# Matrix heads: the backward pass takes the forward pass's score blocks and computes only its own off-diagonal block

## The chip, the cores and the metric

The kernel runs on one core of one Trainium2 chip. The metric is the device time of one launch in microseconds (us). Three runs of the kernel before took 728.07 to 728.33 us, median 728.32 us.

## The reference, cut to what matters

The program is one layer of a hybrid backbone, applied to 128 context tokens and to 256 latent tokens: an input projection, three groups of sequence mixers (RG-LRU, HGRN2, mLSTM), an output projection with a norm, and a mixture of sixteen experts with a norm. The change concerns the mLSTM group, the "matrix heads": four heads of 128 columns, each scanned forward and backward in time. For one direction the reference computes, chunk by chunk:

```python
D = jnp.where(causal, b[:, :, :, None, :] - b[:, :, None, :, :] + log_i[:, :, None, :, :], NEG)
inter = b + m_s[:, :, None]
m_t = jnp.maximum(inter, jnp.max(D, axis=3))
P = jnp.exp(D - m_t[:, :, :, None])
W = P * jnp.einsum('bnthd,bnshd->bntsh', q, k)
num = jnp.einsum('bntsh,bnshe->bnthe', W, v) + s_inter[..., None] * jnp.einsum('bnthd,bnhde->bnthe', q, C_s)
den = jnp.sum(W, axis=3) + s_inter * jnp.einsum('bnthd,bnhd->bnth', q, n_s)
```

The backward direction runs the same function on the flipped q, k, v with its own gates. The scores q.k depend on the pair of tokens (t, s) only, not on the direction; the weights P and the side of the causal mask do depend on it.

## The kernel before

All 384 tokens (128 context, then two blocks of 128 latent tokens) lie in one row. The kernel does not chunk by 64: for each head and direction it forms whole 128x128 blocks. I call a pair (head, direction) a pass, n = 0 to 7; h = n // 2 is the head, d = n % 2 the direction, so even n are forward and odd n backward passes. Each pass needs four score blocks: the diagonal blocks of the three token blocks and one off-diagonal block between the two latent blocks. The forward pass needs latent queries 2 against keys 1, the backward pass queries 1 against keys 2. `W_BLOCKS` (line 247) lists for each direction which columns of a 512-column tile hold which block; the three diagonal blocks have the same columns in both directions, 0, 128 and 384, and the off-diagonal block has 256 to 383.

A function `schedule` (line 100 and on) writes out by hand one list of jobs; TensorE, ScalarE and VectorE each walk through this list in the same order and do their own part of each job. Semaphore waits stand at the head of each part. The jobs of a pass are:

- `ml_rows` (TensorE, line 1489): one matmul broadcasts the row of running maxima of this head and direction to 128 partitions, into columns 0 to 383 of PSUM bank 3. It waits until ScalarE's three exponentials of the pass before have read that bank (`p_exp`).
- `ml_scores` (TensorE, line 1498): three fp32 matmuls (128, 256 and 128 columns) write the four score blocks into bank 4 for even and bank 7 for odd passes. Pass 1 waits for `yh_done`, because bank 7 still holds a tile of the HGRN2 group's output, which VectorE releases in job `yh` (line 2068). Later passes wait for `w_ready`, the product two passes before, which read the same bank.
- `ml_w`: ScalarE takes exponentials of the maxima in bank 3 (lines 1020 and 1026), GpSimd applies the causal mask (line 724), VectorE scales the queries (line 2076) and keys (line 2080) and multiplies the 512 exponentials by the 512 scores (line 2082), which is `w_ready`.
- `ml_cfin` (TensorE): the final state, one matmul of 129 columns.
- `ml_out` (TensorE, line 1520): products with the values and the initial state. It waits for `w_ready` of its own pass, and pass 0 for all of job `yh`.
- `ml_fin` (VectorE, lines 2088 to 2099): denominators, and after the odd pass the statistics of the head's layer norm.
- `ml_rstd`, `ml_norm`, `ml_T`, `ml_gate`: ScalarE's reciprocal deviation, VectorE's normalisation (line 1835), TensorE's transposes (line 1296), VectorE's gain (line 1843), each one or two passes later.

Iteration n of the loop that writes the jobs puts, in this order, rows(n+1), cfin(n), scores(n+1), w(n+1), in odd iterations from 3 on a transpose job, one 128-column unit of the input projection (`fill[n]`: go[1], go[2], go[3], mo[0] to mo[3]) and then out(n) and fin(n). A projection unit on TensorE is 24 matmuls of 384 columns. Its weights are split into a high and a low part by ScalarE (line 843) and VectorE (line 1817) some units ahead. On each engine a job that waits holds everything behind it.

After the last pass TensorE goes on with the output projection. In the trace nearly all matmuls stand on line 1214, that of a helper.

Of the kernel before, what the change touches and what calls it, by code (L numbers as in the profile page):

```python
# [29 lines left out]
ALU = mybir.AluOpType  # L30
# [3 lines left out]
P = 128  # L34
# [6 lines left out]
T = SEQ + LAT  # L41
# [61 lines left out]
def schedule():  # L103

    steps = [("cond",), ("ada_row", 0), ("rows",), ("posT",), ("ada_row", 2), ("ada_col", 0), ("ada_col", 2), ("h", 0)]
# [34 lines left out]
    for n in range(8):  # L140
        h, odd = n // 2, n % 2
        if n < 7:
            steps.append(("ml_rows", n + 1))
        steps.append(("ml_cfin", n))
        if n < 7:
            steps += [("ml_scores", n + 1), ("ml_w", n + 1)]
        if n == 7:
            steps += [("bulk", "mo"), ("ml_out", n), ("ml_fin", n)]
        if h and odd:
            steps += [("ml_T", h - 1), ("ml_gate", h - 1)]  # L150
        if h and not odd:
            steps.append(("ml_rstd", h - 1))
        if n < 7:
            steps.append(fill[n])
        if n == 1:
            steps.append(("modT",))
        if h and not odd:
            steps.append(("ml_norm", h - 1))
        if n < 7:
            steps += [("ml_out", n), ("ml_fin", n)]  # L160
    steps += [("ml_rstd", H - 1), ("bulk", "go")]
    return steps


JOBS = schedule()


# [65 lines left out]
for _job in UNIT:  # L233
# [3 lines left out]
    else:  # L237
# [9 lines left out]
W_BLOCKS = [((0, 0, P, 0), (P, P, T, 1), (3 * P, 2 * P, T, 2)),  # L247
            ((0, 0, P, 0), (P, P, 2 * P, 1), (2 * P, P, T, 2))]
# [16 lines left out]
def build(nc, a, outs):  # L265
    with ExitStack() as ctx:
# [115 lines left out]
        MQ, MK = unit(8), unit(9)  # L382
# [138 lines left out]
        def chunk(ap, c):  # L521
            return ap[:, c * T:(c + 1) * T]
# [689 lines left out]
        def _(pe):  # L1212
            def mm(out, lhsT, rhs, start=True, stop=True, open_=False):
                return pe.matmul(out, lhsT, rhs, start=start, stop=stop, skip_group_check=open_)  # L1214
# [100 lines left out]
            for job in JOBS:  # L1315
# [162 lines left out]
                elif kind == "kT":  # L1478
                    pe.wait_ge(S["s_fin_sb"], 2)
                    for x in range(H):  # L1480
                        last = pe.transpose(ps[:, 4, x * P:(x + 1) * P], chunk(MK, x)[:, 0:P], ident)
                    last.then_inc(S["kT_ready"], 1)
                elif kind == "hg_T":
                    pe.wait_ge(S["o_norm"], NT)
                    for i in (2, 0, 1):
                        for h in range(H):
                            last = pe.transpose(ps[:, 5 + i, h * P:(h + 1) * P], O_N[:, i, h, :], ident)
                        last.then_inc(S["o_T"], 1)
                elif kind == "ml_rows":
                    n = job[1]  # L1490
                    h, d = n // 2, n % 2
                    if n:
                        pe.wait_ge(S["p_exp"], 3 * n)
                    else:
                        pe.wait_ge(S["m_rows"], 2)
                    mm(ps[:, 3, 0:T], row_sel[0:64 + HR, 4 * d + h:4 * d + h + 1].broadcast_to([64 + HR, P]),
                       max_parts[0:64 + HR, :]).then_inc(S["bc_ready"], 1)
                elif kind == "ml_scores":
                    n = job[1]
                    h, d = n // 2, n % 2  # L1500
                    if n == 0:
                        pe.wait_ge(S["kT_sb"], 1)
                    elif n == 1:
                        pe.wait_ge(S["yh_done"], 1)
                    else:
                        pe.wait_ge(S["w_ready"], n - 1)
                    q, k = chunk(MQ, h), chunk(MK, h)
                    for o, t0, t1, i in W_BLOCKS[d]:
                        last = mm(ps[:, (4, 7)[n % 2], o:o + t1 - t0], k[:, i * P:(i + 1) * P], q[:, t0:t1])
                    last.then_inc(S["ml_scores"], 1)  # L1510
                elif kind == "ml_cfin":
                    n = job[1]
                    if n:
                        pe.wait_ge(S["cfin_sb"], 2 * n)
                    else:
                        pe.wait_ge(S["tok_taken"], 2 * NT)
                        pe.wait_ge(S["ones_ready"], 1)
                    pe.wait_ge(S["ke_ready"], n + 1)
                    mm(ps[:, 2, 0:P + 1], KE[:, n % 2, :], MV[:, 0, n // 2, :]).then_inc(S["cfin_ready"], 1)
                elif kind == "ml_out":  # L1520
                    n = job[1]
                    h, d, b = n // 2, n % 2, n % 2
                    if n == 0:
                        pe.wait_ge(S["c0_in"], 16)
                        pe.wait_ge(S["n0_ready"], 1)
                        pe.wait_ge(S["yh_done"], NT)
                    if n >= 2:

                        pe.wait_ge(S["h_done"], n - 1)
                    pe.wait_ge(S["qs_ready"], n + 1)  # L1530
                    pe.wait_ge(S["w_ready"], n + 1)
                    v = [MV[:, i, h, :] for i in range(NT)]
                    o = ps[:, 5 + d, 0:NT * (P + 1)].rearrange("p (i e) -> p i e", i=NT)
                    w, qs, c0 = WW[:, b, :], QS[:, b, :], C0[:, 4 * d + h, :]
                    near, far = (2, 1) if d == 0 else (1, 2)
                    mm(o[:, 0, :], w[:, 0:P], v[0])
                    mm(o[:, near, :], w[:, 2 * P:3 * P], v[far], True, False)
                    mm(o[:, near, :], (w[:, P:2 * P], w[:, 3 * P:4 * P])[near - 1], v[near], False, False)
                    mm(o[:, near, :], qs[:, (near - 1) * P:near * P], c0, False, True)
                    mm(o[:, far, :], (w[:, P:2 * P], w[:, 3 * P:4 * P])[far - 1], v[far], True, False)  # L1540
                    mm(o[:, far, :], qs[:, (far - 1) * P:far * P], c0, False, True).then_inc(S["num_ready"], 1)
                elif kind == "ml_T":
                    normed_T(job[1], bank)
                elif kind == "modT":
                    pe.wait_ge(S["mod2_ready"], 9)
                    for s in range(2):
                        last = mm(bank[32 * s:32 * s + 32, 0:P], modc[:, 16:48, s], ident)
                    last.then_inc(S["z_ready"], 1)
# [207 lines left out]
        def _(dve):  # L1756
            done = {}

            def step(ins, name="dve"):

                done[name] = done.get(name, 0) + 1
                ins.then_inc(S[name], 1)
                dve.wait_ge(S[name], done[name])
# [81 lines left out]
            for job in JOBS:  # L1845
# [223 lines left out]
                elif kind == "ml_w":  # L2069
# [9 lines left out]
                    last = 0 if d else P - 1  # L2079
                    step(ts(KE[:, b, :], KTOK[:, h * P:(h + 1) * P], PW_[:, b, last:last + 1], None, ALU.mult), "ke_ready")  # L2080
                    dve.wait_ge(S["ml_scores"], n + 1)
                    step(tt(WW[:, b, :], PW_[:, b, :], ps[:, (4, 7)[b], :], ALU.mult), "w_ready")
                elif kind == "ml_fin":
                    n = job[1]
                    h, d = n // 2, n % 2
# [366 lines left out]
```

## Time and profile before

| what | us |
|---|---|
| median of three runs | 728.32 |
| the profiled execution's own time | 723.59 |
| its span, first to last instruction | 721.9 |
| TensorE busy in the span | 672.7 (93%) |
| VectorE busy | 578.5 (80%) |
| ScalarE busy | 441.6 (61%) |
| GpSimd busy | 57.0 (8%) |

The profile is of one execution; its own time is 723.59 us, 1.69 us more than the span. All starts below are us from the start of the span. The matrix heads' passes lie between about 252 and 318 us; the output projection, the norm and the routing follow until about 389 us, and the experts until about 700 us. In the lists in order of time each line gives start, duration, engine, line, operation, tiles, partitions x elements and count (x6: six instructions merged); in brackets stands the idle time of the engine ahead of it and what ended that. A TensorE duration includes the pipeline's depth, so the distance from start to start tells what a matmul costs.

### The profile page before, as it was taken

What the parts mean: (1) busy time and instruction counts of PE and PEld (TensorE: products, weight loads), DVE (VectorE), ACT (ScalarE), POOL (GpSimd) and SP (SyncE); (2) the same over time, 40 slices, a digit from 0 to 9 for tenths busy, and PEclk for the clock granted to TensorE, in tenths of its full rate; (3) what the DMA queues carried; (4) which work ended last, traced back from release to release, by engine and by line L of the source; (5) the groups of instructions that cost most, each with busy time, mean ns of one, the idle gap of its engine ahead of it and who ended that gap; (6) DMA issues with size and microseconds to landing.
All of it is one profiled execution on the core that took longest, in us unless ns stands there. A gap on an engine that the chain in (4) does not pass through costs nothing.

```text
span 721.9 us, 12564 instructions
## 1 busy us (share of the span) xinstructions
PE 672.7 (93%) x4906; PEld 557.4 (77%) x4906; DVE 578.5 (80%) x850; ACT 441.6 (61%) x612; POOL 57.0 (8%) x88
## 2 busy tenths in 40 slices
PE   4699999999899999999989999999999999999981
PEld 2587998899688989965878788888888888888740
DVE  2639998798995367679388899999999999999775
ACT  1637866364223356483144689888888888888731
POOL 2060000000010001014002200000000000000220
PEclk9899999999999999999999999999999999999996
DMA  9999596635786599959937999999999999999542
GB/s 321 364 247 334 184 351 234 229 126 201 269 275 199 200 393 406 334 161 331 221 122 273 336 394 400 399 400 399 400 398 400 399 400 399 399 399 399 197 162 87
DMA packets 91325, 219.17 MB, mean 304 GB/s; under 512 B 3339, under 2 KB 3635, under 8 KB 91271
## 3 DMA queue, kind: packets, MB, share of 16 engines
q1 hardware_dynamic: 84928, 199.24, 75.0%
q0 software_dynamic: 5840, 18.94, 8.1%
q8 instruction: 34, 0.56, 0.3%
q10 hardware_dynamic: 503, 0.28, 0.1%
q14 instruction: 20, 0.16, 0.1%
HBM read 179.08 MB, written 39.36 MB: 303 GB/s over the span
## 4 chain that ended last, share of the span: by engine, by line
PE 75%; DVE 15%; ACT 3%; DMA 3%; issue 2%; SPq 1%; DVEq 0%; ACTq 0%
PE ps L1214 71%; DMA ring<-in_w_in 3%; PE ps L1654 2%; DVE w_lo L1817 2%; DVE arena L1977 1%; DVE arena L1976 1%; PE ps L1673 1%; DVE arena L1922 1%; ACT w_hi L843 1%; SPq L562 1%; DVE arena L2165 1%; DVE arena L2391 1%; DVE arena L2160 1%; DVE arena L2393 1%; DVE ln_stats L2151 0%
## 5 line engine op out<-in xcount | busy, mean ns | idle before, releaser
L2293 DVE TENSOR_TENSOR w_lo<-ring,w_hi 128x1024 fp32r<-128x1024 f32 x96 | 114.0, 1219 | 8.3 <-ACT w_hi L1098 7.8
L2293 DVE TENSOR_TENSOR w_lo<-arena,w_hi 128x1024 fp32r<-128x1024 f32 x96 | 113.6, 1219 | 5.6 <-ACT w_hi L1098 5.3
L1098 ACT ACTIVATE w_hi<-ring 128x1024 fp32r<-128x1024 f32 x96 | 100.5, 1062 | 19.2 <-PE ps L1214 19.0
L1098 ACT ACTIVATE w_hi<-arena 128x1024 fp32r<-128x1024 f32 x96 | 101.1, 1065 | 14.9 <-PE ps L1214 14.7
L1214 PE MATMUL ps<-h_hi,w_lo 128*128 128x384 f32 x288 | 101.5, 352 | 7.9 <-DVE w_lo L1817 6.1
L1214 PE MATMUL ps<-w_hi,slot_tokens_lo 128*128 128x512 f32 x256 | 102.6, 401 | 0.8 <-DVE w_lo L2293 0.8
L1214 PE MATMUL ps<-w_hi,slot_tokens_hi 128*128 128x512 f32 x256 | 100.2, 391 | 0.0
L1214 PE MATMUL ps<-w_lo,slot_tokens_hi 128*128 128x512 f32 x256 | 99.8, 390 | 0.0
L1214 PE MATMUL ps<-h_hi,w_hi 128*128 128x384 f32 x288 | 97.3, 338 | 0.0
L1214 PE MATMUL ps<-h_lo,w_hi 128*128 128x384 f32 x288 | 97.2, 337 | 0.0
L1817 DVE TENSOR_TENSOR w_lo<-ring,w_hi 128x1024 fp32r<-128x1024 f32 x44 | 53.6, 1225 | 23.3 <-ACT w_hi L843 22.3
L843 ACT ACTIVATE w_hi<-ring 128x1024 fp32r<-128x1024 f32 x44 | 46.1, 1052 | 31.4 <-PE ps L1214 29.7
L1214 PEld LDWEIGHTS ps<-h_hi,w_lo 128*128 128x128 f32 x288 | 54.5, 189 | 12.6 <-issue 9.4
L1214 PE MATMUL ps<-arena 128*32 128x32 f32 (+5 forms) x1528 | 55.2, 219 | 3.0 <-DVE arena L1978 1.4
L924 ACT ACTIVATE arena<-ps,small 128x384 f32<-128x384 f32 x32 | 18.6, 580 | 61.5 <-PE ps L1214 61.5
L1214 PEld LDWEIGHTS ps<-w_hi,slot_tokens_lo 128*128 128x128 f32 x256 | 48.1, 188 | 10.4 <-issue 1.2
L1214 PEld LDWEIGHTS ps<-w_hi,slot_tokens_hi 128*128 128x128 f32 x256 | 48.0, 188 | 10.3
L1214 PEld LDWEIGHTS ps<-w_lo,slot_tokens_hi 128*128 128x128 f32 x256 | 48.2, 188 | 9.1
L1214 PEld LDWEIGHTS ps<-h_lo,w_hi 128*128 128x128 f32 x288 | 54.7, 190 | 0.5
L1214 PEld LDWEIGHTS ps<-h_hi,w_hi 128*128 128x128 f32 x288 | 54.6, 190 | 0.0
L1214 PE MATMUL ps<-w_hi,expert_act_lo 128*128 128x512 f32 x128 | 51.7, 404 | 2.6 <-DVE expert_act_lo L2311 1.4
L1214 PEld LDWEIGHTS ps<-arena 128*32 128x32 f32 (+3 forms) x1528 | 43.8, 121 | 12.0 <-issue 4.1
(393 smaller groups left out, 1162.2 us busy)
## 6 DMA issues: line engine op xcount, KB each, us to landing
slot_rows<-arena SPq DMA_DIRECT2D x12, 2048.0 KB, 18.4
ring<-in_w_in SPq DMA_DIRECT2D x11, 2048.0 KB, 10.2
ring<-in_w_ada SPq DMA_DIRECT2D x10, 2048.0 KB, 9.1
ring<-in_w_gate SPq DMA_DIRECT2D x8, 2048.0 KB, 18.2
ring<-in_w_up SPq DMA_DIRECT2D x8, 2048.0 KB, 18.4
arena<-in_w_up SPq DMA_DIRECT2D x8, 2048.0 KB, 18.5
ring<-in_w_down SPq DMA_DIRECT2D x8, 2048.0 KB, 14.6
arena<-in_w_gate SPq DMA_DIRECT2D x8, 2048.0 KB, 18.3
```

The costliest lines, as they stand in the source:

```text
L562: sp.dma_start(x_in[:, 0, :], a["x_prompt"][0]).then_inc(S["x_in"], 16)
L843: act.activation(part_unit(w_hi, u % 4, col), raw_unit(p % NSLOT, u % 4, col), ACT.Copy).then_inc(S["hi_ready"], 1)
L924: act.activation(chunk(dst_of[g], c), bank[:, 0:T], ACT.Gelu_apprx_tanh if g == "rg" else ACT.Identity, bias=bias).then_inc(S["z_taken"], 1)
L1098: act.activation(w_hi[:, at_ % 4, :], raw[:, q * QUARTER:(q + 1) * QUARTER], ACT.Copy).then_inc(S["hi_ready"], 1)
L1214: return pe.matmul(out, lhsT, rhs, start=start, stop=stop, skip_group_check=open_)
L1654: last = pe.transpose(ps[:, half, k * P:(k + 1) * P], XG[b][:, (4 * half + k) * P:(4 * half + k + 1) * P], ident)
L1673: last = pe.transpose(ps[:, 2, k * P:(k + 1) * P], AC[:, k * P:(k + 1) * P], ident)
L1817: tt(lo, raw, hi.bitcast(F32), ALU.subtract).then_inc(S["lo_dve"], 1)
L1922: step(dve.tensor_tensor_scan(hv, av, uv, init, ALU.mult, ALU.add))
L1976: step(tt(qh[right_q], qh[right_q], first.broadcast_to(shape), ALU.mult))
L1977: step(tt(kh[1 - right_q], kh[1 - right_q], last.broadcast_to(shape), ALU.mult))
L2293: tt(w_lo[:, at_ % 4, :], raw[:, q * QUARTER:(q + 1) * QUARTER], w_hi[:, at_ % 4, :].bitcast(F32), ALU.subtract).then_inc(S["lo_dve"], 1)
```

## The change

1. `ml_scores` exists for even passes only. It writes the forward direction's four blocks into bank 4 for heads 0 and 2 and bank 7 for heads 1 and 3. Pass 2 takes over the wait for `yh_done`, later passes wait for the product two passes back, the last reader of that bank.
2. In an odd pass, ahead of the matmul of the maxima and behind its wait for `p_exp`, TensorE writes one block of 128 columns, the backward direction's off-diagonal scores, into columns 384 to 511 of bank 3.
3. In an even pass other than the first, the matmul of the maxima waits, beside the wait for `p_exp`, for the product of the pass before, which reads that part of bank 3.
4. VectorE's product in an odd pass is three instructions: the off-diagonal block from bank 3 (128 columns), and the columns 0 to 255 and 384 to 511 from the head's bank.

```diff
         if n < 7:
-            steps += [("ml_scores", n + 1), ("ml_w", n + 1)]
+            steps += ([("ml_scores", n + 1)] if odd else []) + [("ml_w", n + 1)]
...
                     else:
                         pe.wait_ge(S["m_rows"], 2)
+                    if d:
+
+                        mm(ps[:, 3, T:T + P], chunk(MK, h)[:, 2 * P:T], chunk(MQ, h)[:, P:2 * P]).then_inc(S["ml_scores"], 1)
+                    elif n:
+                        pe.wait_ge(S["w_ready"], n)
                     mm(ps[:, 3, 0:T], row_sel[0:64 + HR, 4 * d + h:4 * d + h + 1].broadcast_to([64 + HR, P]),
                        max_parts[0:64 + HR, :]).then_inc(S["bc_ready"], 1)
...
-                    elif n == 1:
+                    elif n == 2:
                         pe.wait_ge(S["yh_done"], 1)
                     else:
-                        pe.wait_ge(S["w_ready"], n - 1)
+                        pe.wait_ge(S["w_ready"], n - 2)
                     q, k = chunk(MQ, h), chunk(MK, h)
-                    for o, t0, t1, i in W_BLOCKS[d]:
-                        last = mm(ps[:, (4, 7)[n % 2], o:o + t1 - t0], k[:, i * P:(i + 1) * P], q[:, t0:t1])
+                    for o, t0, t1, i in W_BLOCKS[0]:
+                        last = mm(ps[:, (4, 7)[h % 2], o:o + t1 - t0], k[:, i * P:(i + 1) * P], q[:, t0:t1])
...
-                    step(tt(WW[:, b, :], PW_[:, b, :], ps[:, (4, 7)[b], :], ALU.mult), "w_ready")
+                    bank = ps[:, (4, 7)[h % 2], :]
+                    if d:
+
+                        step(tt(WW[:, b, 2 * P:T], PW_[:, b, 2 * P:T], ps[:, 3, T:T + P], ALU.mult))
+                        step(tt(WW[:, b, 0:2 * P], PW_[:, b, 0:2 * P], bank[:, 0:2 * P], ALU.mult))
+                        step(tt(WW[:, b, T:T + P], PW_[:, b, T:T + P], bank[:, T:T + P], ALU.mult), "w_ready")
+                    else:
+                        step(tt(WW[:, b, :], PW_[:, b, :], bank, ALU.mult), "w_ready")
```

## Rows read from the trace of the kernel before

**Rows 1.** Busy by stage: stretch, length, PE, PEld, DVE, ACT, POOL, clock, DMA, GB/s.
```profile
250.00:300.00 50.00, 48.61 (x351) 46.52 (x350) 32.50 (x78) 28.65 (x66) 3.92 (x12) 1.00 0.99 368
...
320.00:360.00 40.00, 40.00 (x147) 27.00 (x146) 26.25 (x35) 13.97 (x13) 7.97 (x13) 1.00 0.85 247
360.00:390.00 30.00, 25.50 (x163) 22.57 (x161) 26.50 (x65) 15.35 (x22) 0.00 (x0) 0.94 0.57 210
...
410.00:700.00 290.00, 284.05 (x1303) 227.34 (x1302) 267.24 (x275) 236.77 (x285) 10.04 (x8) 1.00 0.99 377
```

**Rows 2.** The chain of waits, 255 to 330 us: start, length, what.
```profile
263.79 22.07 PE ps L1214 x145
285.86 0.33 PE ps L1296 x3
...
318.22 7.13 PE ps L1214 x16
```

**Rows 3.** Waits of TensorE, 262 to 320 us: total, times, longest.
```profile
PE ps L1214 <- DVE arena L2068: 1.4, 1, 1.4
PE ps L1214 <- DVE arena L1843: 0.4, 1, 0.4
```

**Rows 4.** TensorE in order of time, pass 1: cfin(0), scores(1), go[1].
```profile
262.01 0.38 PE L1214 MATMUL ps<-arena_end,arena 128*128 128x129 f32 x2
263.79 1.15 PE L1214 MATMUL ps<-arena 128*128 128x128 f32 x6 [1.39 <-DVE arena L2068]
264.58 0.53 PE L1214 MATMUL ps<-h_hi,w_lo 128*128 128x384 f32 x1
```

**Rows 5.** TensorE: out(0), rows(2), cfin(1), scores(2), go[2]; then rows(4) and ml_T(0).
```profile
268.97 0.83 PE L1214 MATMUL ps<-arena_end,arena 128*128 128x129 f32 x6
...
270.23 0.42 PE L1214 MATMUL ps<-max_parts,row_sel 100*128 100x384 f32 x1
270.49 0.39 PE L1214 MATMUL ps<-arena_end,arena 128*128 128x129 f32 x2
270.71 1.04 PE L1214 MATMUL ps<-arena 128*128 128x128 f32 x6
271.51 0.42 PE L1214 MATMUL ps<-h_hi,w_lo 128*128 128x384 f32 x1
...
284.34 0.42 PE L1214 MATMUL ps<-max_parts,row_sel 100*128 100x384 f32 x1
...
285.70 0.27 PE L1296 MATMUL ps<-small,arena 128*128 128x128 f32 x1
```

**Rows 6.** VectorE in order of time: yh, product(1); fin(1), product(3), norm(0); norm(1).
```profile
263.05 2.13 DVE L2068 TENSOR_TENSOR arena<-ps,small 128x512 f32<-128x512 f32 x3
...
266.83 0.69 DVE L2082 TENSOR_TENSOR arena<-arena,ps 128x512 f32<-128x512 f32 x1
...
277.83 0.16 DVE L2088 SCALAR_TENSOR_TENSOR arena<-ps,small 128x3 f32<-128x3 f32 x1 [2.11 <-PE ps L1214]
...
282.03 0.69 DVE L2082 TENSOR_TENSOR arena<-arena,ps 128x512 f32<-128x512 f32 x1
...
283.90 1.10 DVE L1835 TENSOR_SCALAR arena<-arena 128x128 f32<-128x128 f32 x3
...
297.08 1.11 DVE L1835 TENSOR_SCALAR arena<-arena 128x128 f32<-128x128 f32 x3 [0.45 <-ACT arena L850]
```

**Rows 7.** VectorE's groups by shape, 262 to 318 us: busy us, mean ns, idle before.
```profile
L1817 DVE TENSOR_TENSOR w_lo<-ring,w_hi 128x1024 fp32r<-128x1024 f32 x5 | 6.1, 1225 | 1.6 <-ACT w_hi L843 1.4
L2082 DVE TENSOR_TENSOR arena<-arena,ps 128x512 f32<-128x512 f32 x7 | 4.8, 688 | 0.4 <-DVE arena L2080 0.2
...
L1835 DVE TENSOR_SCALAR arena<-arena 128x128 f32<-128x128 f32 x9 | 3.1, 345 | 1.1 <-ACT arena L850 0.9
L2076 DVE TENSOR_TENSOR arena<-arena 128x256 f32<-128x256 f32 x7 | 3.0, 425 | 0.3
```

**Rows 8.** Waits of TensorE, 400 to 700 us: the longest of four rows.
```profile
PE ps L1214 <- ACT expert_out L1129: 1.7, 1, 1.7
```

## The prediction

> **What bounds the kernel now.** I read the busy time by stage first [rows 1]: in the stretch of the change, 250 to 300 us, TensorE is busy 48.61 of 50 us at a granted clock of 1.00 (2.4 GHz), VectorE 32.50, ScalarE 28.65. So TensorE sets the pace there, and what TensorE no longer does counts in full unless another engine is then late. Second, the chain of waits through the stretch [rows 2]: from 263.79 it is TensorE for 22.07 us, then 0.33 us of transposes, and so on in three more pieces up to 314; VectorE's short steps fill the rest to 318.22, where TensorE goes on. Third, what TensorE waited for in the stretch [rows 3]: 1.4 us for L2068 (the HGRN output times its gain) and 0.4 us for L1843; nothing else. Last, TensorE's and VectorE's instructions in order of time [rows 4 to 7], for the costs below.
>
> I write rows(n), scores(n), cfin(n), out(n) for the jobs ml_rows, ml_scores, ml_cfin, ml_out of matrix-head pass n: odd n is the backward pass of head n // 2.
>
> **The change part by part.**
>
> *Removed: the three score blocks of the four odd passes.* One scores job is 512 columns and six passes of fp32 (each matmul is two). In the steady part it starts at 270.71 and what follows it starts at 271.51: 0.80 us [rows 5].
>
> *Added: one 128-column block ahead of rows(n) in odd passes.* Two passes. No row has such a pair alone, so by its neighbours: the two passes of 129 columns of cfin take 0.22 us from start to next start (270.49 to 270.71) [rows 5], and three transposes of 128 columns take 0.33 us in the chain [rows 2], 0.11 for one pass, the same. I take 0.22; as ends 0.11, if one pass hides behind the neighbours, and 0.33, if a weight load shows. Net 0.80 - 0.22 = 0.58 us for each odd pass, with 0.47 and 0.69 as ends.
>
> *The wait on L2068 goes.* scores(1) was to write the bank that still held a tile of HGRN output, so it waited for its release; behind it on TensorE's queue stood the whole projection go[1]. Now pass 1 writes its block to the bank of the maxima, which needs no such release, and scores(2), which takes over the wait, comes one pass later, when L2068 (263.05 to 265.18) [rows 6] is long done. After cfin(0), which starts at 262.01, go[1] could start 0.22 us later, at 262.23; the new block ahead of rows(1) makes it 262.45. Before it started at 264.58 [rows 4]. That is 2.13 us earlier: 1.56 of it the wait from start to start, 0.57 the blocks of pass 1. go[1]'s weights are no hindrance: in this stretch L1817 splits the last five of the eight units of go and mo [rows 7], and go[1] is the second. The next consumer of L2068 is out(0), at 268.97 [rows 5], now 266.84, and L2068 ends at 265.18.
>
> *VectorE's product in odd passes becomes three.* One of 512 columns takes 688 ns, one of 256 takes 425, so 128 take about 293 [rows 7]. 293 + 425 + 293 ns and two gaps of 0.03 us (L2068's three take 2.13 us for 3 x 0.69 [rows 6]) make 1.08 us in place of 0.69: 0.39 us later each time. If the two small ones cost 0.35 us (the 345 ns of L1835's 128 columns [rows 7]) it is 0.5.
>
> *A new wait: rows(2), rows(4), rows(6) wait until VectorE's product of the pass before is done.* Queued behind it on TensorE are cfin, scores and the next projection; ScalarE's exponentials wait for rows. What the row shows: rows(2) started at 270.23 [rows 5], now 270.23 - 2.13 = 268.10; the product of pass 1 ended at 266.83 + 0.69 = 267.52 [rows 6], now 267.91. Covered by 0.2 us. For rows(4) I count from the start of VectorE's L2088 at 277.83, which follows TensorE's out(1): the product ends 282.03 + 0.69 - 277.83 = 4.89 later [rows 6], now 5.28; rows(4) came 284.34 - 277.83 = 6.51 later [rows 5], now 6.51 - 0.58 = 5.93. Covered by 0.65 us; rows(6) stands in the same pattern.
> The new matmul writes only columns that VectorE does not read. The Trainium skill, "PSUM — Partial Sum Buffer", section "PSUM bank collisions raise a hardware error", says that two engines must be kept apart by bank, not by address, so the wait cannot be had more cheaply; the sum is the same with it and without it as long as the 0.2 and 0.65 us hold, and no run here shows a collision.
>
> *What is late next.* The first transpose job of normalised heads, ml_T(0), at 285.70 [rows 5] needs L1835, which ends at 283.90 + 1.10 = 285.00 [rows 6]; before it stand the product and a split. TensorE now wants it 0.58 us earlier and VectorE has it 0.39 later: 0.70 - 0.97 leaves it 0.27 us short, and 0.05 for the semaphore (L2068's first tile ends at 263.74, scores(1) starts at 263.79 [rows 4, 6]) makes a stall of 0.32 us. Ends 0 and 0.5. ml_T(1) does not stall: its L1835 at 297.08 stood idle 0.45 us for ScalarE [rows 6], so the 0.39 us go into that. The end of the stage (out(7), VectorE's ml_fin and ml_gate, then the output projection at 318.22 [rows 2]) hangs on TensorE's out(7) and moves with it.
>
> *Behind the stage* nothing has a fixed time. From 318.22 on the chain starts with TensorE's output projection; 320 to 360 has TensorE busy 40.00 of 40 us, 410 to 700 has 284.05 of 290 [rows 1]. Loads there are issued when TensorE or VectorE frees a buffer, so they move too.
>
> *Sum:* 2.13 + 3 x 0.58 - 0.32 = 3.55 us. The profiled execution took 723.59 us (span 721.9), so it would take 720.1. The median of the runs shown is 728.32, 4.73 us more, of which the profile shows nothing; I take the same difference from it: 728.32 - 3.5 = 724.8 us. With each term at its good end (2.24 + 3 x 0.69) it is 724.0, with the bad ends (2.02 + 3 x 0.47 - 0.5) 725.4.
>
> **Rivals.**
>
> *A: the wait moves to rows(2).* Its cover is the thinnest, 0.2 us. From L2068 at 263.05 to the product at 266.83 VectorE works in one queue [rows 6], and it does not move forward with TensorE. If the product is 0.5 to 1 us later than I say, TensorE loses 0.3 to 0.8 us there, and if ml_T(0) and rows(4), rows(6) bind by as much, some 1.5 us more. For it: three pieces, each with a wait for the one before, in place of one. Against: the 0.03 us gaps of L2068. With 0.55 at rows(2) the gain is 3.55 - 0.55 - 1.5 = 1.5 us at worst, 3.0 if only rows(2) binds; in between 2.0, time 726.3.
>
> *B: the gain is swallowed behind the stage.* DMA is at a share of 0.99 from 410 to 700 us [rows 1]; if the transfers set the pace of the experts, it matters little when TensorE comes. For it: that share. Against: TensorE's waits from 400 to 700 us are four rows, all on ScalarE or VectorE, the longest 1.7 us [rows 8], and the transfers' issues hang on the same consumers. Time 728.3, the same.
>
> *C: slower, by TensorE's clock.* From 360 to 390 us, where TensorE is busy only 25.50 of 30 us, the granted clock was 0.94 of full speed [rows 1]: 6% of 30 us lost to the 1.2 GHz level is 3.6 us at that level, and each such spell costs half of itself, 1.8 us, if it falls on work that sets the end. The change shifts this stretch against whatever lowers the clock. Place: the norm and routing from 360 us and the first expert behind it. It decides from two spells more than now, and for slower by over 0.2% it takes three: 728.32 - 3.5 + 3 x 1.8 = 730.2. Against: in the other stretches the granted clock is 1.00, also from 250 to 300, where TensorE has its gap [rows 1]. The Trainium skill, "TensorE: Matmul & The Clock Gate", section "Part 1: The HAM clock gate", says that an idle TensorE drops to 1.2 GHz and returns with sustained work; the trace agrees that it fell in a stretch with idle time, and shows what it costs only there.
>
> **How the numbers follow.** My forecast has 0.62, A 0.17, B 0.14, C with all else that is slower 0.07. The forecast's own range is 724.0 to 725.4. Leaving out C and most of B, the range is 723.6 to 727.2. About 0.2% (1.5 us) is what a measurement tells from no change. Faster by more than that: forecast, A, and the part of B in which 2 us come through, 0.82; within it 0.11; slower 0.07.
>
> **What would show it.** On TensorE: after cfin(0) go[1] starts within 0.3 us, with no wait on L2068; odd passes have two fp32 passes of 128 columns ahead of the maxima and none of 256; a wait of about 0.3 us on L1835 ahead of ml_T(0); no wait on the product ahead of rows(2), rows(4), rows(6). On VectorE: four products of 512 columns, and four times 128, 256, 128. The output projection resumes near 314.7 instead of 318.22, and the experts' first matmuls come as much earlier. I am wrong if TensorE idles on the product, or if 318 moves by 3.5 us and the span does not.

## The result, and the profile after

The changed kernel takes 723.40 us (median of 7 executions, 721.21 to 725.15); the kernel before beside it takes 728.07 us (7 executions, 725.72 to 730.48). The ratio is 0.9933, 95% interval 0.9913 to 0.9953: faster by 0.5 to 0.9%. I had said 724.8 us and 723.6 to 727.2, so the direction and the place were right and the time lies 0.2 us below the range. The profiled execution took 721.21 us, with a span of 719.5.

The busy time by stage of the kernel after (columns as in [rows 1]):

```profile
250.00:300.00 50.00, 49.67 (x354) 47.73 (x353) 34.84 (x86) 28.82 (x67) 4.74 (x14) 1.00 1.03 387
...
360.00:390.00 30.00, 27.36 (x160) 24.60 (x159) 24.84 (x72) 13.17 (x19) 1.08 (x2) 0.83 0.42 153
```

TensorE's idle time in the first stretch went from 50.00 - 48.61 to 50.00 - 49.67 us, 1.06 us less, and VectorE is busy 2.34 us more [rows 1]. The second line holds something else: from 360 to 390 us the granted clock is 0.83, where it was 0.94. That comes back below.

TensorE in order of time, after: the block of pass 1, rows(1), cfin(0), go[1]; out(0), rows(2), cfin(1), scores(2), go[2]; rows(4), then ml_T(0); the output projection's second half.

```profile
260.94 0.47 PE L1214 MATMUL ps<-arena 128*128 128x128 f32 x2
261.17 0.43 PE L1214 MATMUL ps<-max_parts,row_sel 100*128 100x384 f32 x1
261.43 0.39 PE L1214 MATMUL ps<-arena_end,arena 128*128 128x129 f32 x2
261.57 0.42 PE L1214 MATMUL ps<-h_hi,w_lo 128*128 128x384 f32 x1
...
265.85 0.83 PE L1214 MATMUL ps<-arena_end,arena 128*128 128x129 f32 x6
...
267.23 0.41 PE L1214 MATMUL ps<-max_parts,row_sel 100*128 100x384 f32 x1
267.48 0.39 PE L1214 MATMUL ps<-arena_end,arena 128*128 128x129 f32 x2
267.70 1.04 PE L1214 MATMUL ps<-arena 128*128 128x128 f32 x6
268.50 0.42 PE L1214 MATMUL ps<-h_hi,w_lo 128*128 128x384 f32 x1
...
280.67 0.42 PE L1214 MATMUL ps<-max_parts,row_sel 100*128 100x384 f32 x1
...
282.52 0.52 PE L1296 MATMUL ps<-small,arena 128*128 128x128 f32 x3 [0.33 <-DVE arena L1840]
...
313.71 1.55 PE L1214 MATMUL ps<-ring,arena 128*128 128x512 f32 x3 [0.45 <-DVE arena L1848]
```

go[1] follows cfin(0) with no wait in between; in [rows 4] cfin(0) was followed by 1.39 us of idle time and six passes. The stall that I had forecast at ml_T(0) is there, 0.33 us on L1840 (the norm, L1835 before). The whole list of TensorE's waits from 258 to 316 us, beside [rows 3]:

```profile
PE ps L1214 <- DVE arena L1848: 0.5, 1, 0.5
PE ps L1296 <- DVE arena L1840: 0.3, 1, 0.3
```

VectorE in order of time, after: L2073 (L2068 before), the three pieces of product(1), and of product(3) the last piece, then a weight split and the norm of head 0 [rows 6].

```profile
262.24 2.14 DVE L2073 TENSOR_TENSOR arena<-ps,small 128x512 f32<-128x512 f32 x3
...
266.02 0.29 DVE L2090 TENSOR_TENSOR arena<-arena,ps 128x128 f32<-128x128 f32 x1
266.34 0.42 DVE L2091 TENSOR_TENSOR arena<-arena,ps 128x256 f32<-128x256 f32 x1
266.80 0.29 DVE L2092 TENSOR_TENSOR arena<-arena,ps 128x128 f32<-128x128 f32 x1
...
279.80 0.29 DVE L2092 TENSOR_TENSOR arena<-arena,ps 128x128 f32<-128x128 f32 x1
280.12 1.22 DVE L1822 TENSOR_TENSOR w_lo<-ring,w_hi 128x1024 fp32r<-128x1024 f32 x1
281.27 1.11 DVE L1840 TENSOR_SCALAR arena<-arena 128x128 f32<-128x128 f32 x3
```

**A stage to measure in.** Executions of one kernel differ, and part of that lies ahead of the change: the first HGRN transpose, which both kernels have in front of all that was changed, starts at 260.08 us in the trace before and at 259.27 in the trace after (one line of each):

```profile
260.08 1.47 PE L1487 MATMUL ps<-small,arena 128*128 128x128 f32 x12
```

```profile
259.27 1.47 PE L1487 MATMUL ps<-small,arena 128*128 128x128 f32 x12
```

So I count from that transpose, and call the time up to the resumption of the output projection (318.22 [rows 2]; 313.71) the stage. Where each row of before was, and is, on that clock, and what I had forecast:

| start of | before | after | earlier by | forecast |
|---|---|---|---|---|
| go[1] | 4.50 | 2.30 | 2.20 | 2.13 |
| out(0) | 8.89 | 6.58 | 2.31 | 2.13 |
| rows(2) | 10.15 | 7.96 | 2.19 | 2.13 |
| rows(4) | 24.26 | 21.40 | 2.86 | 2.71 |
| ml_T(0) | 25.62 | 23.25 | 2.37 | 2.39 |
| ml_T(1) (299.63; 295.80) | 39.55 | 36.53 | 3.02 | 2.97 |
| output projection | 58.14 | 54.44 | 3.70 | 3.55 |

The stage went as forecast to 0.2 us in every row. The timed difference is 4.67 us between the medians, 1.0 us more than the stage holds. So two questions are left: whether it is the parts of the change that I named that make up the stage, and where the rest is from.

### The profile page after: what moved, and what is told of

Same layout as the page of the kernel before. It is cut to its first block, busy times and chain, and to the rows that moved or that the text cites. A ratio compares the mean times of both kernels' runs of the same rounds, so it can differ in the third digit from the quotient of the medians.

```text
span 719.5 us, 12543 instructions
## 1 busy us (share of the span) xinstructions
PE 672.2 (93%) x4890; PEld 557.5 (77%) x4890; DVE 580.0 (81%) x858; ACT 441.0 (61%) x612; POOL 57.0 (8%) x88
## 4 chain that ended last, share of the span: by engine, by line
PE 74%; DVE 15%; ACT 4%; DMA 3%; issue 2%; SPq 1%; DVEq 0%; ACTq 0%
PE ps L1214 71%; DMA ring<-in_w_in 3%; DVE w_lo L1822 2%; PE ps L1659 2%; DVE arena L1982 1%; DVE arena L1981 1%; PE ps L1678 1%; DVE arena L1927 1%; SPq L562 1%; ACT w_hi L843 1%; DVE arena L2403 1%; DVE arena L2405 1%; DVE arena L1920 0%; DVE arena L2177 0%; ACT arena L952 0%
## 5 line engine op out<-in xcount | busy, mean ns | idle before, releaser
L1214 PE MATMUL ps<-arena 128*32 128x32 f32 (+5 forms) x1512 | 52.1, 218 | 1.6 <-DVE arena L1983 1.4
L1214 PE MATMUL ps<-w_hi,expert_act_hi 128*128 128x512 f32 x128 | 50.7, 396 | 0.0
```

## The experiments

Theory: the gain is the stage's, made of a wait (go[1] no longer stands behind L2068) and of shorter score blocks, and what is gained at 314 us arrives at the end in full. Rivals: one of the two does it all; the gain is swallowed behind the stage; the time comes from somewhere else and the stage only goes along. "Earlier by" is always against the stage of before, 58.14 us. The ratio is to the kernel before, run beside it.

| kernel | stage, us | median, us (executions) | ratio, 95% interval |
|---|---|---|---|
| before, again | 58.11 | 728.28 (12) | 1.0005 [0.9984, 1.0025] |
| after, again | 54.45 | 723.51 (6) | 0.9928 [0.9907, 0.9949] |
| wait only | 56.44 | 725.20 (12) | 0.9964 [0.9946, 0.9982] |
| blocks only | 55.78 | 723.27 (8) | 0.9930 [0.9906, 0.9955] |
| after with delay | 58.15 | 726.76 (12) | 0.9988 [0.9968, 1.0008] |
| before with delay | 61.96 | 731.76 (10) | 1.0054 [1.0032, 1.0076] |
| product late | 57.85 | 727.6 (1) | one execution, no interval |
| norm first | 53.94 | 721.98 (6) | 0.9911 [0.9888, 0.9933] |
| norm first, again | 53.92 | 722.42 (9) | 0.9938 [0.9914, 0.9962] |
| before, filled | 58.09 | 726.70 (12) | 0.9990 [0.9974, 1.0006] |
| after, filled | 54.43 | 724.65 (12) | 0.9958 [0.9942, 0.9975] |
| after, filled, norm first | 53.94 | 724.71 (9) | 0.9952 [0.9933, 0.9971] |

**Both kernels again**, unchanged, for the spread of executions and for a second trace of each.

> The kernel before against itself, to see how far two sets of executions of one program lie apart. Stage theory (the change is worth what its stage shows, about 3.6 us, and the rest of the 4.7 us between the medians is spread from execution to execution): the interval holds 1.000 and single executions lie 3 to 5 us apart, as the seven of before did (725.7 to 730.5). In the trace, from the start of the HGRN transposes (L1487) to the output projection's second half, 58.1 us again, while the stretch from 358 us to the experts' first matmuls differs by a us or more. Downstream theory (the change saves over 1 us behind its stage as well): the same interval, but single executions within 2 us, and the stretch from 358 us to the experts the same as in the first profile, 30.6 us.

> The changed kernel once more. Stage theory: gain between 3 and 4.5 us, ratio 0.9938 to 0.9959, and from L1487 to the output projection's second half 54.4 us again. Downstream theory: gain near 4.9 us, ratio 0.9933, and behind the stage it is at least 1 us shorter than the kernel before run beside it.

The stages repeat to 0.03 us, and the timed gain repeats too: 0.9928 lies below the 0.9938 to 0.9959 that the stage theory had written down and close to the downstream theory's 0.9933, so by the timed runs that expectation of mine was missed. The traces show no saving behind the stage to go with it: the span less the stage is 663.8 and 667.4 us in the two traces of before, 665.1 and 667.8 in the two of after. What stands ahead of the stage and behind it does not repeat: the same kernel before has a span of 721.9 us in its first trace and 725.5 in its second. Note where the first lies: of all 105 timed executions of the kernel before (722.8 to 731.5 us, mean 727.83, standard deviation 1.61) only one was faster than the 723.59 us of the profile that I predicted from.

**The wait alone**: before, with scores(1) put behind go[1] in TensorE's order, blocks and products as they were.

```
-            steps += [("ml_scores", n + 1), ("ml_w", n + 1)]
+            steps += ([("ml_scores", n + 1)] if n else []) + [("ml_w", n + 1)]
...
             steps.append(fill[n])
+        if n == 0:
+            steps.append(("ml_scores", 1))
```

> The kernel before, with the score blocks of pass 1 moved behind the projection unit go[1]: the wait on the HGRN output goes, all 24 score matmuls stay. Stage theory: go[1] starts at cfin(0) + 0.22 us, 1.56 us earlier, nothing else in the stage gets shorter: from L1487 to the output projection 58.1 - 1.6 = 56.5 us, time 1.6 us less. Rival (the wait only moves: out(0) or the product of pass 1 is late instead): 57.5 to 58.1 us.

The stage is 1.70 us shorter (56.44), where the wait's term was 1.56. TensorE, go[1] and the output projection:

```profile
261.95 0.39 PE L1216 MATMUL ps<-arena_end,arena 128*128 128x129 f32 x2
262.09 0.42 PE L1216 MATMUL ps<-h_hi,w_lo 128*128 128x384 f32 x1
...
316.46 7.13 PE L1216 MATMUL ps<-ring,arena 128*128 128x512 f32 x16 [0.44 <-DVE arena L1845]
```

**The blocks alone**: after, with go[1] made to wait for the first tile of L2073 again.

```
                 elif kind == "chan":
                     _, g, c = job
+                    if (g, c) == ("go", 1):
+                        pe.wait_ge(S["yh_done"], 1)
```

> The changed kernel with go[1] made to wait for the same release of the HGRN tile as before: the wait stays, the blocks go. Stage theory: from L1487 to the output projection 58.1 - 4 x 0.58 + 0.32 = 56.1 us, time 2.0 us less; TensorE waits for L1840 ahead of the first transposes, 0.3 us. Rival (the blocks are worth more than their start-to-start 0.58 us, or the wait is worth less than 1.56): 55.0 us or less, time 3 us less.

```profile
263.02 0.39 PE L1214 MATMUL ps<-arena_end,arena 128*128 128x129 f32 x2
264.61 0.41 PE L1214 MATMUL ps<-h_hi,w_lo 128*128 128x384 f32 x1 [1.21 <-issue]
...
316.64 7.13 PE L1214 MATMUL ps<-ring,arena 128*128 128x512 f32 x16 [0.45 <-DVE arena L1850]
```

The wait is there: the profile names no releaser for its 1.21 us, but go[1] starts 0.10 us behind the end of the first tile (264.51). The stage is 2.36 us shorter, 55.78 us where 56.1 was expected. The two parts alone give 1.70 + 2.36 = 4.06 us, together 3.70, for two reasons that the rows show. With the wait in place the new block of pass 1 lies inside it and costs nothing: go[1] starts 264.61 - 260.86 = 3.75 us into the stage, 0.75 earlier than before, and out(0) at 268.88 - 260.86 = 8.02, 0.87 earlier, where 0.80 of blocks went; in the changed kernel the block costs 0.23 us (260.94 to 261.17). And the new wait of rows(2), 0.12 us in the changed kernel, is not there: rows(2) follows out(0) by 270.13 - 268.88 = 1.25 us, as before (1.26). Neither part does it all. The timed medians don't tell the parts apart as the stage does: blocks only was timed as fast as the whole change, though its stage is 1.34 us longer.

**The gain given back.** If the time at the end is the time at which the output projection resumes, then delaying TensorE by the stage gain must undo the change, and must slow the kernel before by as much. Seventeen products of 128 columns with the identity, into a bank that nobody reads at that point, stand ahead of out(0) in each kernel:

```
                         pe.wait_ge(S["yh_done"], NT)
+                        for _ in range(17):
+                            mm(ps[:, 5, 0:P], ident, ident)
```

> The changed kernel with 17 idle products of 128 columns (two passes, 0.22 us each, 3.77 us) ahead of out(0): it gives the stage's gain back and keeps the change. Stage theory: from L1487 to the output projection 58.1 us, and the time equals the kernel before: ratio 1.000, interval holding it. Downstream theory (some 1.3 us of the gain come from something the change does behind or beside its stage): still 1.3 us faster, ratio 0.998, and in the trace a stretch behind the stage that is shorter than in both traces of the kernel before.

> The kernel before with the same 17 products ahead of out(0): the same 3.77 us as a dose in the other direction. Stage theory: each us of TensorE in this stage is a us of the launch: ratio 1.005, stage 61.9 us. Rival (times answer to the stage's length more than one to one, or to where the later stretches fall): ratio 1.007 or above, or 1.003 or below.

Stage and time follow: the changed kernel with the delay has the stage of before and 0.12% less time (the interval reaches to 0.08% more), and the kernel before loses 0.54% (0.32 to 0.76%; 3.9 us, for 3.82 in the stage). So nothing behind the stage swallows the gain, and delay of TensorE there is paid in full. In means the delayed changed kernel is still 1.0 us (+-0.9) ahead of all executions of before: the same excess as without the delay.

**The cover of rows(2), rows(4), rows(6)** (my rival A). The first of the three pieces of an odd pass's product is done four times: 3 x 0.32 us more on VectorE in each odd pass, the same value written again.

```
                         step(tt(WW[:, b, 2 * P:T], PW_[:, b, 2 * P:T], ps[:, 3, T:T + P], ALU.mult))
+                        (the same line three times more)
```

> The changed kernel with the first of VectorE's three products done four times in odd passes, so that the product is ready 0.96 us later. The forecast's covers say: rows(2) has no cover left and is 0.9 us later, rows(4) and rows(6) have 0.58 and lose 0.4 us each, the first transposes lose 0.5 us more: stage 54.45 + 2.2 = 56.6 us, with waits of TensorE on the product in three places. Rival (the new wait has more cover than was worked out): 55.0 us, the transposes alone.

TensorE's rows that wait, and then the sums of its waits from 258 to 326 us:

```profile
269.02 0.41 PE L1214 MATMUL ps<-max_parts,row_sel 100*128 100x384 f32 x1 [0.85 <-DVE arena L2095]
...
283.01 0.41 PE L1214 MATMUL ps<-max_parts,row_sel 100*128 100x384 f32 x1 [0.29 <-DVE arena L2095]
...
285.29 0.52 PE L1296 MATMUL ps<-small,arena 128*128 128x128 f32 x3 [0.77 <-DVE arena L1840]
```

```profile
PE ps L1214 <- DVE arena L2095: 1.4, 3, 0.9
PE ps L1214 <- DVE arena L1848: 1.0, 1, 1.0
PE ps L1296 <- DVE arena L1840: 0.8, 1, 0.8
```

The stage took 57.85 us, 1.25 more than I had put down: a miss. The places were as named, but I had not added up that each odd pass is late again: against the changed kernel rows(2) starts 0.97 us later in the stage, rows(4) 1.52, ml_T(0) 1.95, ml_T(1) 2.46, the output projection 3.41. Nearly all of 4 x 0.96 = 3.84 us of extra VectorE time reaches the end: in the changed kernel a product that is longer by this much is paid almost one to one. A smaller addition was not tried; at rows(4) the changed kernel still has 0.58 us of cover, at rows(2) and ml_T(0) none.

**The stall at ml_T(0).** The norm of the head goes one job forward in VectorE's order, ahead of the weight split at 280.12.

```
+        if h and not odd:
+            steps.append(("ml_norm", h - 1))
         if n < 7:
             steps.append(fill[n])
         if n == 1:
             steps.append(("modT",))
-        if h and not odd:
-            steps.append(("ml_norm", h - 1))
```

> The changed kernel, with VectorE normalising a head ahead of the next weight split instead of behind it. Stage theory: the 0.33 us that TensorE waits for L1840 ahead of the first transposes goes, nothing else moves: from L1487 to the output projection's second half 54.1 us instead of 54.45, which a timed run cannot tell from the changed kernel (ratio near 0.993 to the kernel before). Rival (the split is then late for ScalarE and the projection, or VectorE idles for ScalarE's deviation): 54.4 us or more.

> The changed kernel with the norm of a head one job earlier, a second time. Its first run was 721.98 us, 6.0 us (in means) below the kernel before beside it, with a stage only 4.2 us shorter. If that excess of 1.8 us belongs to the kernel, the median is 721.5 to 722.5 again, a ratio near 0.991. If it was the spread of executions behind the stage, the gain is the stage's 4.2 us and the median is about 723.7, a ratio of 0.994, within the spread of the changed kernel's 723.4. Stage 53.9 us in both cases.

```profile
PE ps L1214 <- DVE arena L1848: 0.5, 1, 0.5
```

That is the whole list of TensorE's waits from 258 to 326 us: the stall is gone, and the stage is 0.50 us shorter than the changed kernel's, in both runs. The timed gain was 6.0 us the first time (+-1.0, in means), which I took for more than the stage, and 4.3 the second (+-1.5), which is the stage's 4.2. The second run did not repeat the excess of the first; with these intervals the two say no more than that.

**The excess.** In each trace I cut the time behind the stage. From the output projection's resumption to VectorE's second residual sum of row tile 1 it is 40.80 to 40.82 us in all fourteen traces, and from the first slot selection to the last expert's activations 297.2 to 297.4 (299 in two, wait only and after with delay). What moves is the routing stretch between the two (28.7 to 31.6 us), the tail from the last expert's activations to the end (36.8 to 39.5) and the time ahead of the stage (258.8 to 262.0). The kernel before alone covers nearly all of the first, 28.69 and 31.55. In the routing stretch it is TensorE's clock. Output projection and router in the trace before:

```profile
373.88 0.39 PE L1214 MATMUL ps<-w_hi,ym_hi 128*128 128x512 f32 x1
374.10 0.39 PE L1214 MATMUL ps<-w_out_lo,ym_hi 128*128 128x512 f32 x1
...
379.02 1.92 PE L1214 MATMUL ps<-router_w,extra 128*128 128x16 f32 x16
```

and in the trace after:

```profile
371.47 0.63 PE L1214 MATMUL ps<-w_out_hi,ym_lo 128*128 128x512 f32 x1
371.90 0.63 PE L1214 MATMUL ps<-w_out_hi,ym_hi 128*128 128x512 f32 x1
...
374.98 2.86 PE L1214 MATMUL ps<-router_w,extra 128*128 128x16 f32 x16
```

512 columns every 0.43 us in place of 0.22 are the 1.2 GHz level. The second trace of before has it too; its busy time from 360 to 390 us:

```profile
360.00:390.00 30.00, 28.27 (x147) 24.63 (x146) 23.97 (x56) 15.35 (x22) 0.00 (x0) 0.77 0.52 188
```

So the clock falls there in both kernels, more in some executions and less in others, and the first trace of before had the shortest routing stretch of all (28.69, as before with delay), and, but for after with delay (36.81), the shortest tail (36.87). Over the fourteen traces the length of the routing stretch goes with the clock from 360 to 390 us: 28.7 to 29.5 us where it is 0.94 or 0.95, 31.2 to 31.6 where it is 0.77. The Trainium skill, "TensorE: Matmul & The Clock Gate", section "Part 1: The HAM clock gate", says that the gate's window runs freely and does not start with the kernel, so that the number of slow matmuls changes from run to run; the traces agree with the outcome (28.69 and 31.55 us for the same program), though here in the middle of the kernel, and none of them shows the window.

To see whether the excess is clock lost behind the stage, both kernels got more work for TensorE there: the router's matmuls of a row tile woven between the projection's of the next, five dense products of 128x384 ahead of the last transposes of that stretch, and four and seven around the last expert's transposes.

```
+                    if i and half:
+                        routed(i - 1, 2 * k)
+                        routed(i - 1, 2 * k + 1)
...
+                        dense(2, out_hi[:, 0, 0:P], out_hi[:, 1, 0:T], 5)
...
+                dense(0, tokens[:, 0:P], tokens, 4)
...
+                dense(0, tokens[:, 0:P], tokens, 7)
```

> The kernel before, with TensorE given more work in the two places behind the stage in which its granted clock fell: the router's matmuls of a row tile stand between the output projection's matmuls of the next, five 128x384 products stand ahead of the last transposes before routing, and four and seven around the last expert's second set of transposes. The stage itself is not touched: 58.1 us from the first HGRN transpose to the output projection's resumption. Theory (the 1.0 to 2.2 us by which the timed gain of the kernels with the block change exceeds their stage gain are falls of TensorE's clock behind the stage, more of them in the kernel before): the clock falls less from 350 to 400 us and at the last expert, the executions lie closer together than the 724 to 731 us of the kernel before, and the median is 1 to 2 us lower, 726 to 727. Rival (the excess has nothing to do with the clock): the median is 728 or, by the added matmuls, up to 1 us more.

> The same addition in the changed kernel. Stage 54.4 us. Theory: with the clock held in both, the change is worth its stage gain and no more: 3.7 us below the median of the kernel before with the same addition, so 722.3 to 723.3, as little or no gain over the changed kernel's 723.4. Rival: the excess is still there, 4.9 to 5.2 us below its counterpart.

> The same addition in the changed kernel with the norm of a head put one job earlier in VectorE's order. Stage 53.9 us. If the two add up, 0.5 us below the changed kernel with the addition alone: about 722. If the norm's place was worth the 1.2 us that its timed run showed beyond the changed kernel, 721.5. Where the added matmuls cost more than the clock gives back, 723 or more.

The theory was only half met. Before, filled, came out as written (726.70, and a standard deviation of 1.1 us in place of 1.6), though the interval of its ratio holds 1, so that a shorter time is not shown. The changed kernel came out slower than forecast, 724.65, and the third no faster than the second. With the filling the two kernels are 2.8 us apart (+-1.1, in means), which holds the stage's 3.7 and not the rival's 4.9. But the clock was not held. In the trace of after, filled:

```profile
360.00:370.00 10.00, 9.46 (x53) 1.00 0.05 18
370.00:380.00 10.00, 7.95 (x53) 0.83 0.84 302
...
690.00:720.00 30.00, 12.22 (x28) 0.78 0.18 72
```

(stretch, length, TensorE busy and count, clock, DMA share, GB/s). The fall at the last expert, which some traces of the unfilled kernels have and others not, is absent in the three filled ones (7.2 us from its activations to its output in each, where the others have 7.2 or 8.6 to 8.8; over that time the granted clock is 0.80 in the trace after and 1.00 in the first of before). But the output stage behind it takes 22.6 to 23.3 us in them up to VectorE's last step, against 20.2 in the trace after, with a clock over 690 to 720 us that is no higher (0.78 to 0.84; 0.79 after). The filling is not needed for that: the five unfilled traces without the fall at the last expert have 21.1 to 23.8 there (before 21.2, after with delay 21.1, wait only 23.2, norm first 23.4, before with delay 23.8), and the six with the fall have 20.2 each. So in every trace in which 1.5 us were won at the last expert, 0.9 to 3.6 us were lost behind it; why, the runs don't show. So the excess changed with the work behind the stage while the stage's gain stayed (58.09 - 54.43 = 3.66 us); which of the moving pieces holds it, the runs don't show. A lower mean clock of the kernel before does not show: the mean granted clock of an execution is 0.977 in the mean of 98 of before and 0.976 in the mean of 13 of the changed kernel.

## Where the prediction was right, and where it was wrong

*TensorE sets the pace of the stretch, and what it no longer does counts in full:* right. Its idle time fell by the wait on L2068, the stage by 3.70 us, and the two kernels with a delay show that TensorE's time there is paid at the end.

*The wait on L2068, 2.13 us:* 2.20 at go[1], 2.31 at out(0), 0.07 us beyond the good end of 2.24. The wait is gone, as said. cfin(0) takes 0.14 us to go[1] (261.43 to 261.57), where I had 0.22; and go[1]'s first product takes 0.26 us to the next (261.57 to 261.83), where behind the score blocks it took 0.37 (264.58 to 264.95).

*Odd passes, 0.58 us each:* 0.67, 0.65 and 0.68 for passes 3, 5 and 7 (rows(2) to rows(4), ml_T(0) to ml_T(1), ml_T(1) to the output projection). I took 0.09 us too little three times. Pass 3 shows where. Before, from out(1)'s last pair over rows(3), cfin(2) and scores(3) to go[3]'s second product:

```profile
277.41 0.39 PE L1214 MATMUL ps<-arena 128*128 128x129 f32 x2
277.55 0.42 PE L1214 MATMUL ps<-max_parts,row_sel 100*128 100x384 f32 x1
277.81 0.39 PE L1214 MATMUL ps<-arena_end,arena 128*128 128x129 f32 x2
278.03 1.04 PE L1214 MATMUL ps<-arena 128*128 128x128 f32 x6
...
279.09 0.34 PE L1214 MATMUL ps<-h_lo,w_hi 128*128 128x384 f32 x1
```

After, where the first line holds out(1)'s last pair and the new block together, and the fourth is go[3]'s first product:

```profile
274.40 0.61 PE L1214 MATMUL ps<-arena 128*128 128x129 f32 x4
274.77 0.42 PE L1214 MATMUL ps<-max_parts,row_sel 100*128 100x384 f32 x1
275.03 0.39 PE L1214 MATMUL ps<-arena_end,arena 128*128 128x129 f32 x2
275.17 0.42 PE L1214 MATMUL ps<-h_hi,w_lo 128*128 128x384 f32 x1
275.43 0.34 PE L1214 MATMUL ps<-h_lo,w_hi 128*128 128x384 f32 x1
```

The new block costs 0.37 - 0.14 = 0.23 us, as much as alone in pass 1 (260.94 to 261.17) and as forecast (0.22). What I had too small is what went: cfin takes 0.14 us to go[3] where it took 0.22 to the score blocks (277.81 to 278.03), so 0.08 us went beside the 0.80. From line to line it is 1.68 us before and 1.03 after, 0.65. In blocks only, where the new block of pass 1 costs nothing, that pass gave 0.87 us, the 0.80 and most of a tenth more.

*Three products in place of one:* 0.29, 0.42 and 0.29 us with gaps of 0.03, end to end 1.07 (266.02 to 267.09); forecast 1.08.

*The new wait of rows(2), covered by 0.2 us:* the cover was just gone. The product ends at 267.09 and rows(2) starts at 267.23; it took 1.38 us from out(0), where it was 1.26 before, 0.12 more. TensorE had come 0.18 us earlier than I said, and a released matmul starts 0.14 us behind the product's end (0.14 in product late too, 268.88 to 269.02, and at ml_T(0), 282.38 to 282.52), not 0.05. The profile lists no wait for it; it is seen only in the starts. At rows(4) the product ends at 280.09, 0.58 us ahead; forecast 0.65. Rival A named the right place, but its price here was 0.12 us, and product late shows what it is when it does bind.

*The stall at ml_T(0), 0.32 us:* 0.33 by the profile, 0.49 in the starts (2.86 to 2.37), and moving the norm gave 0.50 back.

*The sum, 3.55 us:* 3.70. That it came out to 0.15 us is in part luck: 0.44 us more than forecast came from the wait (0.18) and the three odd passes (0.09, 0.07, 0.10), and 0.29 less from rows(2) (0.12) and the stall (0.17).

*Behind the stage nothing has a fixed time* (against rival B): right, by the delayed kernels.

*Rival C* had the right place and the wrong consequence. The clock does fall from 360 to 390 us, and fell further in the trace after (0.83) than in the first before (0.94), which made the routing stretch 1.4 us longer there (30.11 against 28.69). But before does the same in other executions (0.77), so it is no cost of the change. And the rows that the prediction went by left out a second place: from 690 to 720 us the granted clock was 0.81 in the same trace of before.

*Where it failed: the step from the sum to a time.* The sum was right to 0.15 us. The prediction then says "I take the same difference from it: 728.32 - 3.5 = 724.8 us", and builds the range on the terms of the stage alone (724.0 to 725.4; the wider range begins at 723.6, 0.4 us lower, and gives no row for that). Two things were put at nothing there, without a reason. The first is the error of a median. The three executions shown before lay within 0.26 us, and I took that for the spread; 105 of them have a standard deviation of 1.61 us, and 13 of the changed kernel one of 1.30, so a median of seven is itself uncertain by about 0.7 us (1.25 x 1.4 / sqrt 7), and a difference of two by about 0.9. The second is a difference outside the stage: the routing stretch, the tail and the time ahead of the stage move by up to 3 us each, and the kernels were taken to be alike there. The 4.73 us between profile and median cancel in 728.32 - 3.5, but they were the sign of this: the profile of before had caught a nearly shortest case.

Of the 1.4 us between 724.8 and 723.4, 0.15 is the stage, 0.25 the median of before (728.07 beside the changed kernel, 728.32 shown), 0.05 the rounding of 3.55, and the remaining 1 us is not in the stage: it lies ahead of it or behind it, or is the error of the medians. All executions together: 723.13 against 727.83 us, 4.70 +- 0.77, so 1.0 +- 0.8 us more than the stage. The other unfilled kernels with the change point the same way: after with delay 1.0 +- 0.9, blocks only 2.1 +- 1.6, norm first 1.1 +- 0.9 in its 15 executions. These four together (48 executions) are 1.2 +- 0.6 us faster than their stages say, and the two unfilled kernels that keep the score blocks of before (wait only, before with delay; 22 executions) 0.1 +- 0.9. The filled pair is against it (2.8 +- 1.1, where the stage has 3.7), and so are the traces, in which the span less the stage is no shorter after. So a part of the miss may be real and go with the shorter score blocks; what makes it stays open.

**The best version seen** is the changed kernel with the norm first: stage 53.9 us, ratios 0.9911 and 0.9938, all 15 executions 5.3 +- 0.9 us below before. Its stage beats the changed kernel's by 0.5 us in both runs; by the timed runs alone (722.57 and 723.13 us in means) the two can't be told apart.

## What to carry to other kernels

Count a change in a stage between two instructions that every trace has, one ahead of the change and one behind: the stage repeated to 0.03 us where the whole time moved by several, and it told parts of 0.5 us apart that timing could not. From the stage to a time, add the spread of whole executions to the range, and ask whether the profile shown is a typical one; a few close timings don't measure that spread. And where a wait goes, look at which engine's queue is full next: here VectorE, at two places whose times the rows gave to 0.2 and 0.3 us.

## What was not expected of the hardware

- A pair of fp32 passes of 128 columns costs TensorE 0.23 us, alone (260.94 to 261.17) and behind another pair (0.37 - 0.14). But cfin's pair of 129 columns takes 0.22 us to the next start ahead of score blocks and 0.14 ahead of a projection product.
- In the eight traces without a slower clock at the last expert, filled or not, 1.5 us were won there and the output stage behind it was 0.9 to 3.6 us longer than in the six traces with it.
- The granted clock was 0.83 in a stretch in which TensorE was busy 7.95 of 10 us by the profile (after, filled, 370 to 380 us), and the same program took 28.7 us for its routing stretch in one execution and 31.6 in another.
